# Moving the low-part subtractions of the FFN up-projection from VectorE to GpSimd in a four-layer hybrid trunk

## The chip, the cores and the metric

The kernel runs on one core of a Trainium2 chip. The metric is the device time of one execution in microseconds. The kernel is written instruction by instruction for each engine, with semaphores written out by hand, so what each engine does and in which order is exactly what the code says.

## The reference

512 frames of width 1024 get 16 learned meta tokens in front of them (528 positions) and pass through four layers. Each layer has one token mixer (latent attention, HGRN2, S5, retention in turn) and then a gated MLP with a causal convolution of width 3. Both are residual branches behind an RMSNorm. The part that the change touches is the MLP:

```python
def conv_glu_ffn(a, w_up, conv_w, conv_b, w_down):
    u = a @ w_up                                   # (528, 1024) @ (1024, 5632)
    u = lax.conv_general_dilated(u, conv_w[:, None, :], (1,), [(2, 0)],
        dimension_numbers=("NWC", "WIO", "NWC"), feature_group_count=u.shape[-1]) + conv_b
    gate, val = jnp.split(u, 2, axis=-1)           # two halves of 2816
    return (jax.nn.silu(gate) * val) @ w_down      # (528, 2816) @ (2816, 1024)
```

All data is float32.

## The kernel before

**Split products.** TensorE multiplies in a rounded 32-bit format. To keep float32 accuracy each operand is held as a high part (the rounded value) and a low part (the value minus its high part), and each product is three matmuls: high by high, high by low, low by high. This is `project` (L229 to L241).

**Weights.** All weights come as one stream of units, 128 partitions by 8 blocks of 128 columns (512 KB). The queue of SyncE loads unit u into slot u mod 4 of `raw`, once the low part of unit u-4 has been made (`load_unit`). ScalarE makes the high part into `wr` (`round_unit`, L208), once unit u-4 has been used by TensorE. Another engine then makes the low part, `wr` low = `raw` - `wr` high, 128x1024 (`split_unit`, L216), and increments `lo_ready`. TensorE waits for `lo_ready` before each unit. Weights are prepared `AHEAD` = 3 units ahead.

**The FFN stage of a layer** has an up part of 44 units and a down part of 24. It begins with the RMSNorm statistics (`norm_dve`, a chain of small operations whose last value TensorE spreads over the partitions at L260, copied by L327 to `rstd`). Meanwhile TensorE already works on the first two units. In the up part a unit gives one tile of 128 channels by 528 positions in PSUM. The gate tile and the value tile follow one another (`s` = 0 and 1). Two such tiles are called a pair here, and a pass of the loop holds two pairs (`j` = 0 and 1), so four units. For each tile VectorE runs L466 (scale by `rstd`, PSUM to SBUF) and then three convolution taps, each waiting for the one before: L475, L478, L481. After the gate tile ScalarE applies Silu (L523). After the value tile VectorE multiplies the two (L485, "hidden", into `scr[:, 3]`) and ScalarE rounds the product into `hid` (L526, "hi"). The low part of `hid` is L457, `low`.

**Who subtracts.** In the up part VectorE does both subtractions: `split_unit` behind each L466, and `low` one tile later. GpSimd waits at L553 through the whole up part. In the down parts and in the mixers GpSimd does the weight splits.

**The order on ScalarE** in the up part is written out by hand: `round_unit`, Silu, `round_unit`, hi, and so on, each in turn. The rounding for one unit therefore stands behind the Silu or the hi of an earlier tile.

**The down part** starts with units 44 to 46 of the stage, which the up part prepared. TensorE waits for the low parts of `hid` (`up_low`), tile 20 and 21 only in the third unit (`late`). The stage before the S5 mixer is special: VectorE runs the mixer's `setup` within the down part, and ScalarE's rounding of later weights stands behind `tail_hi_` and `tail_square_`, which wait for VectorE's residual add L505.

Of the kernel before, what the change touches and what calls it, by code (L numbers as in the profile page):

```python
# [20 lines left out]
F32 = mybir.dt.float32  # L21
F32R = mybir.dt.float32r
ALU = mybir.AluOpType
# [14 lines left out]
AHEAD = 3  # L38
# [14 lines left out]
KT = FFN // P  # L53
# [54 lines left out]
def trunk(nc, a, stages):  # L108
# [3 lines left out]
    first = SUBLAYERS.index(stages[0])  # L112
# [3 lines left out]
    with ctx:  # L116
        def sem(name):
            return ctx.enter_context(nc.semaphore(name))
# [19 lines left out]
        hid = sb("hid", [P, KT, 2, T], F32R)  # L138
# [5 lines left out]
        scr = sb("scr", [P, 4, T])  # L144
# [18 lines left out]
        lo_ready = sem("lo_ready")  # L163
# [13 lines left out]
        up_dve = Order(sem("up_dve"), [n for j in range(2) for n in  # L177
                                       [(n, j, s) for s in range(2) for n in ("tap0", "tap1", "conv")] + [("hidden", j)]])
        up_act = Order(sem("up_act"), [(n, j) for j in range(2) for n in ("silu", "hi")])
        up_low = Order(sem("up_low"), [("lo", j) for j in range(2)])  # L180
        pads = sem("pads")
        out_written = sem("out_written")
        def tile(g):
# [26 lines left out]
        def split_unit(pool, u0, i=0, per=0):  # L210

            if u0 >= n_units and not per:
                return
            s = u0 % RING
            pool.wait_ge(hi_ready, u0 + i * per + 1)
            pool.tensor_tensor(wr[:, s, 1].rearrange("p a b -> p (a b)"), raw[:, s, :],  # L216
                               wr[:, s, 0].rearrange("p a b -> p (a b)").bitcast(F32), ALU.subtract).then_inc(lo_ready, 1)
# [191 lines left out]
        def ffn_pe(pe, n, layer, u0, g0, last):  # L409
            x = split_tiles(xs, range(DT))  # L410
            ug, gg = u0, g0 + 1

            def up(s, i):
                pe.wait_ge(lo_ready, ug + s + 1 + i * 4)
                pe.wait_ge(tile_free, gg + s - 3 + i * 4)
                project(pe, tile(gg + s), (ug + s) % RING, 0, x, True, True, unit_done)

            first_tiles_pe(pe, n, u0, g0)
            for s in range(2, 4):
                up(s, 0)  # L420
            with pe.Fori(1, KT // 2) as i:
                for s in range(4):
                    up(s, i)
            ug, gg = u0 + 2 * KT, gg + 2 * KT


            end = (layer + 1) * (KT // 2) - 1
            pe.wait_ge(up_low.sem, up_low.done(("lo", 1), end - 1))
            late = {KT - 2 + j: (up_low.sem, up_low.done(("lo", j), end)) for j in range(2)}
            with pe.Fori(0, DT // 4) as i:  # L430
                for m in range(4):
                    pe.wait_ge(tile_free, gg + m - 3 + i * 4)
                    k0 = 0
                    for j, nb in enumerate(DOWN):
                        u = ug + 3 * m + j
                        pe.wait_ge(lo_ready, u + 1 + i * 12)
                        x, before = split_tiles(hid, range(k0, k0 + nb)), {k - k0: w for k, w in late.items()}
                        if last:
                            project_real(pe, flat(gg + m), u % RING, x, j == 0, j == 2, unit_done, before)
                        else:  # L440
                            project(pe, tile(gg + m), u % RING, 0, x, j == 0, j == 2, unit_done, before)
                        k0 += nb

        def ffn_dve(dve, n, layer, u0, g0, last):
            norm_dve(dve, n, g0)
            gg = g0 + 1
            R = layer * (KT // 2)
            dve.wait_ge(convp_landed, 16 * (layer + 1))
            dve.wait_ge(pads, 1)
            dve.wait_ge(lo_ready, u0 + AHEAD)  # L450

            def low(j, i, back):

                dve.wait_ge(up_act.sem, up_act.done(("hi", j), R + i - back))
                lo = hid[:, bass.ds(i * 2 + j - 2 * back, 1), 1].rearrange("p a b -> p (a b)")
                hi = hid[:, bass.ds(i * 2 + j - 2 * back, 1), 0].rearrange("p a b -> p (a b)")
                dve.tensor_tensor(lo, scr[:, 3], hi.bitcast(F32), ALU.subtract).then_inc(up_low.sem, up_low.one(("lo", j)))  # L457

            def turn(i, first):

                for j in range(2):
                    for s in range(2):
                        q = 2 * j + s
                        cp = lambda c, q=q: convp[:, bass.ds(q + 4 * i, 1), c]
                        dve.wait_ge(unit_done, u0 + q + 1 + i * 4)
                        dve.tensor_tensor(halves(ub[:, s, 2:]), tile(gg + q), halves(rstd[:]), ALU.mult)\  # L466
                           .then_inc(tile_free, 1)
                        if q or not first:
                            split_unit(dve, u0 + AHEAD + q - 1, i, 4)
                        if q == 2:  # L470
                            low(0, i, 0)
                        if q == 0 and not first:
                            low(1, i, 1)
                        dve.wait_ge(tile_free, gg + q + 1 + i * 4)
                        dve.tensor_scalar(scr[:, s], ub[:, s, 2:], cp(2), cp(3), ALU.mult, ALU.add)\  # L475
                           .then_inc(up_dve.sem, up_dve.one(("tap0", j, s)))
                        dve.wait_ge(up_dve.sem, up_dve.done(("tap0", j, s), R + i))
                        dve.scalar_tensor_tensor(scr[:, s], ub[:, s, 1:T + 1], cp(1), scr[:, s], ALU.mult, ALU.add)\  # L478
                           .then_inc(up_dve.sem, up_dve.one(("tap1", j, s)))
                        dve.wait_ge(up_dve.sem, up_dve.done(("tap1", j, s), R + i))  # L480
                        dve.scalar_tensor_tensor(scr[:, s], ub[:, s, 0:T], cp(0), scr[:, s], ALU.mult, ALU.add)\  # L481
                           .then_inc(up_dve.sem, up_dve.one(("conv", j, s)))
                    dve.wait_ge(up_dve.sem, up_dve.done(("conv", j, 1), R + i))
                    dve.wait_ge(up_act.sem, up_act.done(("silu", j), R + i))
                    dve.tensor_tensor(scr[:, 3], scr[:, 2], scr[:, 1], ALU.mult)\  # L485
                       .then_inc(up_dve.sem, up_dve.one(("hidden", j)))

            turn(0, True)
            with dve.Fori(1, KT // 2) as i:
                turn(i, False)  # L490
            split_unit(dve, u0 + 2 * KT + AHEAD - 1)
            low(1, KT // 2 - 1, 0)
            ug, gg = u0 + 2 * KT, gg + 2 * KT
            setup = setup_of(n + 1)
            if setup:
                setup[2](dve)
            dve.wait_ge(up_low.sem, up_low.done(("lo", 1), R + KT // 2 - 1))
            def down(m, i):
                dve.wait_ge(unit_done, ug + 3 * m + 3 + i * 12)
                if last:  # L500
                    hm = h[:, m + 4 * i, META:T]
                    dve.tensor_tensor(hm, flat(gg + m)[:, 0:SEQ], hm, ALU.add).then_inc(tile_free, 1)  # L502
                else:
                    hm = h[:, m + 4 * i].rearrange("p (a b) -> p a b", a=2)
                    dve.tensor_tensor(hm, tile(gg + m), hm, ALU.add).then_inc(tile_free, 1)  # L505
                    dve.wait_ge(tile_free, gg + m + 1 + i * 4)
                    tail_low_(dve, n + 1, m, i)
                    tail_sum_(dve, n + 1, m, i)
            for m in range(DT):
                down(m, 0)  # L510
                if setup:
                    setup[3](dve, m)
# [36 lines left out]
                tail_square_(act, n + 1, m)  # L549

        def ffn_pool(pool, n, layer, u0, g0, last):
            ug = u0 + 2 * KT
            pool.wait_ge(lo_ready, ug + AHEAD)  # L553
            if last:
                for u in range(ug + AHEAD, n_units):
                    split_unit(pool, u)
                return
            with pool.Fori(0, DT // 4) as i:
                for m in range(4):
                    for j in range(3):  # L560
                        split_unit(pool, ug + AHEAD + 3 * m + j, i, 12)
# [2168 lines left out]

        @block.gpsimd
        def _(pool):
            for u in range(3):
                split_unit(pool, u)
            for n, (kind, name, u0, g0) in enumerate(at):
                last = n == len(at) - 1 and not DEBUG
                if kind == "ffn":
                    ffn_pool(pool, n, int(name[3]) - layer0, u0, g0, last)
                else:
                    mixer[n]["pool"](pool)  # L2740
# [200 lines left out]
```

## Time and profile before

| | |
|---|---|
| median of 3 runs | 2960.99 us (2958.99 to 2964.18) |
| the profiled execution | 2958.99 us, span of its instructions 2957.2 us |
| mean granted TensorE clock | 0.979 of full |
| PE busy | 2831.5 us (96%) |
| PE weight loads busy | 2693.0 us (91%) |
| DVE (VectorE) busy | 1781.3 us (60%) |
| ACT (ScalarE) busy | 903.1 us (31%) |
| POOL (GpSimd) busy | 669.5 us (23%) |

Read the table with care: the busy shares are means over stages that have different limits. VectorE's share is far higher in the up parts than in the down parts, and GpSimd is idle in the first and busy in the second. What one engine is worth has to be read stage by stage.

### The profile page before, as it was taken

The page shows a single profiled execution, that of the slowest core. Times are in us where ns is not written, and L with a number is a line of the kernel's source. Part 1 is how long each engine was busy: PE and PEld are TensorE (multiplying, and loading weights), DVE is VectorE, ACT ScalarE, POOL GpSimd, SP SyncE. Part 2 cuts the span into 40 slices and gives each one's busy share as a digit, 9 for nine tenths or more (in the row PEclk, how much of TensorE's full clock was granted, in tenths as well). Part 3 has the DMA queues.
Part 4 walks back from the last instruction along what each step waited for, and adds up shares of the span by engine and source line. Part 5 has one row for each costly group of instructions (what it writes and reads, how often), then busy time and mean ns, then how long its engine had stood idle before and what let it go on. Part 6 is the DMA issues. An engine that isn't in the chain of part 4 may idle for free. (4 is left out here: it accounts for less than half of the span.)

```text
span 2957.2 us, 57416 instructions
## 1 busy us (share of the span) xinstructions
PE 2831.5 (96%) x23020; PEld 2693.0 (91%) x23020; DVE 1781.3 (60%) x2690; ACT 903.1 (31%) x1356; POOL 669.5 (23%) x328
## 2 busy tenths in 40 slices
PE   8999999998999799999878999999999999999999
PEld 7878999998888799999868999999988888899987
DVE  5444777614777657779797587741343635787730
ACT  4443322223333232222264322222112212322221
POOL 3111000143222220003532400024423334200033
PEclk9999999999999899999979999999999999999999
DMA  3101222332111122223300222233322122122232
GB/s 130 44 24 43 79 92 92 102 97 87 50 57 57 36 75 89 92 92 94 109 1 17 92 81 90 92 107 100 106 80 94 58 86 78 45 86 92 92 109 83
DMA packets 65555, 231.49 MB, mean 78 GB/s; under 512 B 8048, under 2 KB 8816, under 8 KB 64912
## 3 DMA queue, kind: packets, MB, share of 16 engines
q1 hardware_dynamic: 62784, 222.56, 23.4%
q10 hardware_dynamic: 2640, 7.02, 0.7%
q8 instruction: 102, 1.67, 0.2%
q14 instruction: 29, 0.24, 0.0%
HBM read 227.45 MB, written 2.10 MB: 78 GB/s over the span
## 5 line engine op out<-in xcount | busy, mean ns | idle before, releaser
L238 PE MATMUL ps<-xs,wr 128*128 128x264 f32 x12864 | 1578.8, 284 | 17.5 <-POOL wr L216 9.5
L238 PEld LDWEIGHTS ps<-xs,wr 128*128 128x128 f32 x12864 | 1563.4, 189 | 24.0 <-POOL wr L216 9.5
L216 POOL TENSOR_TENSOR wr<-raw,wr 128x1024 fp32r<-128x1024 f32 x240 | 586.6, 2449 | 2081.9 <-ACT wr L208 2081.4
L238 PE MATMUL ps<-hid,wr 128*128 128x264 f32 x5376 | 657.9, 285 | 11.7 <-POOL wr L216 4.7
L238 PEld LDWEIGHTS ps<-hid,wr 128*128 128x128 f32 x5376 | 654.9, 189 | 13.7 <-POOL wr L216 5.1
L208 ACT ACTIVATE wr<-raw 128x1024 fp32r<-128x1024 f32 x416 | 434.5, 1049 | 438.6 <-PE ps L238 360.0
L216 DVE TENSOR_TENSOR wr<-raw,wr 128x1024 fp32r<-128x1024 f32 x176 | 214.2, 1217 | 0.0
L466 DVE TENSOR_TENSOR ub<-ps,rstd 128x528 f32<-128x528 f32 x176 | 124.5, 707 | 145.4 <-PE ps L238 144.7
L526 ACT ACTIVATE hid<-scr 128x528 f32 x88 | 56.8, 645 | 382.3 <-DVE scr L485 382.3
L523 ACT ACTIVATE scr<-scr 128x528 f32<-128x528 f32 x88 | 56.9, 646 | 368.1 <-DVE scr L481 368.1
L478 DVE SCALAR_TENSOR_TENSOR scr<-ub,convp,scr 128x528 f32<-128x528 f32 x176 | 135.3, 769 | 24.7 <-DVE scr L475 19.8
L481 DVE SCALAR_TENSOR_TENSOR scr<-ub,convp,scr 128x528 f32<-128x528 f32 x176 | 135.3, 769 | 24.3 <-DVE scr L478 2.7
L505 DVE TENSOR_TENSOR h<-ps,h 128x528 f32<-128x528 f32 x24 | 17.0, 708 | 208.7 <-PE ps L238 208.4
L225 PE MATMUL ps<-hid,wr 128*128 128x512 f32 x528 | 122.2, 393 | 0.0
L225 PEld LDWEIGHTS ps<-hid,wr 128*128 128x128 f32 x528 | 99.1, 188 | 22.8
L1634 ACT ACTIVATE work<-work 128x528 f32<-128x528 f32 (+2 forms) x120 | 57.5, 517 | 169.7 <-DVE work L1515 78.5
L475 DVE TENSOR_SCALAR scr<-ub,convp 128x528 f32<-128x528 f32 x176 | 97.0, 551 | 0.1
L353 ACT ACTIVATE xs<-h,gains 128x528 fp32r<-128x528 f32 x56 | 40.9, 736 | 152.3 <-DVE h L505 75.1
L369 DVE SCALAR_TENSOR_TENSOR xs<-h,gains,xs 128x528 fp32r<-128x528 f32 x56 | 68.5, 1230 | 24.1 <-ACT xs L353 23.0
L502 DVE TENSOR_TENSOR h<-ps,h 128x512 f32<-128x512 f32 x8 | 5.5, 692 | 110.5 <-PE ps L225 110.5
L344 DVE TENSOR_TENSOR sqsum<-sqsum,scr 128x528 f32<-128x528 f32 x64 | 64.6, 1009 | 8.3 <-ACT scr L361 6.4
L485 DVE TENSOR_TENSOR scr<-scr 128x528 f32<-128x528 f32 x88 | 62.3, 708 | 8.8
(287 smaller groups left out, 2294.5 us busy)
## 6 DMA issues: line engine op xcount, KB each, us to landing
raw<-in_stream SPq DMA_DIRECT2D x416, 512.0 KB, 3.5
work<-in_ret_tab ACTq DMA_DIRECT2D x4, 1056.0 KB, 5.6
h<-in_h SPq DMA_DIRECT2D x8, 264.0 KB, 6.0
out<-h SPq DMA_DIRECT2D x8, 256.0 KB, 4.1
work<-in_s_b ACTq DMA_DIRECT2D x1, 512.0 KB, 3.5
work<-in_s_c ACTq DMA_DIRECT2D x1, 512.0 KB, 4.8
convp<-in_convp ACTq DMA_DIRECT2D x4, 88.0 KB, 2.2
work<-in_mla_tab ACTq DMA_DIRECT2D x1, 264.0 KB, 2.6
```

Of the source, the lines that this page charges most:

```text
L208: act.activation(wr[:, s, 0].rearrange("p a b -> p (a b)"), raw[:, s, :], ACT.Copy).then_inc(hi_ready, 1)
L216: pool.tensor_tensor(wr[:, s, 1].rearrange("p a b -> p (a b)"), raw[:, s, :], wr[:, s, 0].rearrange("p a b -> p (a b)").bitcast(F32), ALU. ...
L225: mm = pe.matmul(out[:, 0:SEQ], wr[:, slot, w, k], x[k][v][:, META:T], start=start and k == 0 and p == 0, stop=stop and k == len(x) - 1 an ...
L238: mm = pe.matmul(out[:, q], wr[:, slot, w, b0 + k], x[k][v][:, q * HALF:(q + 1) * HALF], start=start and k == 0 and p == 0, stop=stop and ...
L344: dve.tensor_tensor(sqsum[:], sqsum[:], scr[:, 2 + m % 2], ALU.add)\
L369: eng.scalar_tensor_tensor(xs[:, m + 4 * i, 1], h[:, m + 4 * i], gain_of(n, m, i), xs[:, m + 4 * i, 0].bitcast(F32), ALU.mult, ALU.subtrac ...
L466: dve.tensor_tensor(halves(ub[:, s, 2:]), tile(gg + q), halves(rstd[:]), ALU.mult)\
L475: dve.tensor_scalar(scr[:, s], ub[:, s, 2:], cp(2), cp(3), ALU.mult, ALU.add)\
L478: dve.scalar_tensor_tensor(scr[:, s], ub[:, s, 1:T + 1], cp(1), scr[:, s], ALU.mult, ALU.add)\
L481: dve.scalar_tensor_tensor(scr[:, s], ub[:, s, 0:T], cp(0), scr[:, s], ALU.mult, ALU.add)\
L485: dve.tensor_tensor(scr[:, 3], scr[:, 2], scr[:, 1], ALU.mult)\
L1634: act.activation(out, x, func, **kw).then_inc(o.sem, o.one(name))
```

## The change

In the four up parts the weight splits (44 units a layer, 128x1024) and the subtractions for `hid` (22 a layer, 128x528) go from VectorE to GpSimd. GpSimd's order in a pass of the loop is: split, split, low of `hid` for j = 0, split, split, low of `hid` for j = 1. VectorE gets one wait more: before it overwrites `scr[:, 3]` it waits until GpSimd has read the tile before. VectorE's loop loses its first pass written out apart, and GpSimd's wait at L553 goes.

```diff
-        up_low = Order(sem("up_low"), [("lo", j) for j in range(2)])
+        up_pool = Order(sem("up_pool"), [("lo", j) for j in range(2)], start=1)
...
         def ffn_dve(dve, n, layer, u0, g0, last):
...
-            dve.wait_ge(lo_ready, u0 + AHEAD)
-
-            def low(j, i, back):
-
-                dve.wait_ge(up_act.sem, up_act.done(("hi", j), R + i - back))
...
-                dve.tensor_tensor(lo, scr[:, 3], hi.bitcast(F32), ALU.subtract).then_inc(up_low.sem, up_low.one(("lo", j)))
-
-            def turn(i, first):
-
+            with dve.Fori(0, KT // 2) as i:
                 for j in range(2):
                     for s in range(2):
...
                         dve.tensor_tensor(halves(ub[:, s, 2:]), tile(gg + q), halves(rstd[:]), ALU.mult)\
                            .then_inc(tile_free, 1)
-                        if q or not first:
-                            split_unit(dve, u0 + AHEAD + q - 1, i, 4)
-                        if q == 2:
-                            low(0, i, 0)
-                        if q == 0 and not first:
-                            low(1, i, 1)
...
                     dve.wait_ge(up_act.sem, up_act.done(("silu", j), R + i))
+
+                    dve.wait_ge(up_pool.sem, up_pool.done(("lo", j), R + i) - 1)
                     dve.tensor_tensor(scr[:, 3], scr[:, 2], scr[:, 1], ALU.mult)\
                        .then_inc(up_dve.sem, up_dve.one(("hidden", j)))
-
-            turn(0, True)
-            with dve.Fori(1, KT // 2) as i:
-                turn(i, False)
-            split_unit(dve, u0 + 2 * KT + AHEAD - 1)
-            low(1, KT // 2 - 1, 0)
...
         def ffn_pool(pool, n, layer, u0, g0, last):
+            R = layer * (KT // 2)
+            with pool.Fori(0, KT // 2) as i:
+                for s in range(4):
+                    split_unit(pool, u0 + AHEAD + s, i, 4)
+                    j = s // 2
+                    if s % 2 == 1:
+                        pool.wait_ge(up_act.sem, up_act.done(("hi", j), R + i))
+                        lo = hid[:, bass.ds(i * 2 + j, 1), 1].rearrange("p a b -> p (a b)")
+                        hi = hid[:, bass.ds(i * 2 + j, 1), 0].rearrange("p a b -> p (a b)")
+                        pool.tensor_tensor(lo, scr[:, 3], hi.bitcast(F32), ALU.subtract)\
+                            .then_inc(up_pool.sem, up_pool.one(("lo", j)))
             ug = u0 + 2 * KT
-            pool.wait_ge(lo_ready, ug + AHEAD)
```

TensorE's waits on `up_low` become waits on `up_pool` at the same places.

## Rows read from the trace of the kernel before

**Rows 1.** Busy time by engine in the first layer's up part.

```profile
core 0: us, PE busy (x) PEld busy (x) DVE busy (x) ACT busy (x) POOL busy (x), PEclk, DMA share, GB/s
320.00:575.00 255.00, 255.00 (x2118) 255.00 (x2117) 198.90 (x265) 71.09 (x89) 4.14 (x2) 1.00 0.28 91
```

**Rows 2.** Timeline, one pair in the first up part: start, length, instruction, idle before.

```profile
505.31 0.65 ACT L523 ACTIVATE scr<-scr 128x528 f32<-128x528 f32 x1 [3.97 <-DVE scr L481]
505.86 1.04 ACT L208 ACTIVATE wr<-raw 128x1024 fp32r<-128x1024 f32 x1
506.30 0.71 DVE L466 TENSOR_TENSOR ub<-ps,rstd 128x528 f32<-128x528 f32 x1 [1.03 <-PE ps L238]
506.93 1.22 DVE L216 TENSOR_TENSOR wr<-raw,wr 128x1024 fp32r<-128x1024 f32 x1
508.06 0.55 DVE L475 TENSOR_SCALAR scr<-ub,convp 128x528 f32<-128x528 f32 x1
508.76 0.77 DVE L478 SCALAR_TENSOR_TENSOR scr<-ub,convp,scr 128x528 f32<-128x528 f32 x1 [0.15 <-DVE scr L475]
509.68 0.77 DVE L481 SCALAR_TENSOR_TENSOR scr<-ub,convp,scr 128x528 f32<-128x528 f32 x1
510.48 0.71 DVE L485 TENSOR_TENSOR scr<-scr 128x528 f32<-128x528 f32 x1
511.33 0.65 ACT L526 ACTIVATE hid<-scr 128x528 f32 x1 [4.43 <-DVE scr L485]
511.88 1.05 ACT L208 ACTIVATE wr<-raw 128x1024 fp32r<-128x1024 f32 x1
512.09 0.71 DVE L466 TENSOR_TENSOR ub<-ps,rstd 128x528 f32<-128x528 f32 x1 [0.90 <-PE ps L238]
...
513.85 0.70 DVE L457 TENSOR_TENSOR hid<-scr,hid 128x528 f32 x1
```

**Rows 3.** Timeline, the start of the first up part.

```profile
320.84 24.36 PE L238 MATMUL ps<-xs,wr 128*128 128x264 f32 x200
321.13 0.71 DVE L327 COPY rstd<-ps 128x528 f32<-128x528 f32 x1 [2.52 <-PE ps L260]
...
325.31 1.22 DVE L216 TENSOR_TENSOR wr<-raw,wr 128x1024 fp32r<-128x1024 f32 x1
...
337.65 0.71 DVE L485 TENSOR_TENSOR scr<-scr 128x528 f32<-128x528 f32 x1
338.49 0.71 DVE L466 TENSOR_TENSOR ub<-ps,rstd 128x528 f32<-128x528 f32 x1
```

**Rows 4.** Timeline of the retention stage, VectorE and GpSimd at work together.

```profile
2207.42 0.71 DVE L2460 TENSOR_TENSOR work<-work 128x528 f32<-128x528 f32 x1
2207.86 5.35 POOL L216 TENSOR_TENSOR wr<-raw,wr 128x1024 fp32r<-128x1024 f32 x2 [8.15 <-ACT wr L208]
2208.05 2.90 DVE L2461 TENSOR_TENSOR work<-work 128x528 f32<-128x528 f32 x1
...
2210.88 2.90 DVE L2462 TENSOR_TENSOR work<-work 128x528 f32<-128x528 f32 x1
...
2221.57 2.31 DVE L287 TENSOR_SCALAR ub<-ub 128x132 int32<-128x132 f32 x1
```

**Rows 5.** All instructions of four lines: count, duration ns min/median/max.

```profile
L216 POOL TENSOR_TENSOR wr<-raw,wr x240: 2341/2397/2945, 7.1 to 2935.2; 128x1024 fp32r<-128x1024 f32 x120
L2628 POOL TENSOR_TENSOR hid<-spare,hid x16: 1301/1330/2015, 2236.6 to 2552.6; 128x528 fp32r<-128x528 f32 x16
L369 DVE SCALAR_TENSOR_TENSOR xs<-h,gains,xs x56: 754/770/2901, 6.2 to 2579.5; 128x528 fp32r<-128x528 f32 x56
L505 DVE TENSOR_TENSOR h<-ps,h x24: 707/708/708, 580.2 to 2083.2; 128x528 f32<-128x528 f32 x24
```

**Rows 6.** Timeline, the second layer's down part with the S5 setup.

```profile
1330.41 63.82 PE L238 MATMUL ps<-hid,wr 128*128 128x264 f32 x528
...
1334.87 0.71 DVE L485 TENSOR_TENSOR scr<-scr 128x528 f32<-128x528 f32 x1
...
1337.57 4.67 DVE L1897 TENSOR_SCALAR ub<-ub 128x32 f32<-128x32 f32 x2 [0.23 <-DMA ub<-in_s_lam]
...
1393.55 0.71 DVE L505 TENSOR_TENSOR h<-ps,h 128x528 f32<-128x528 f32 x1
...
1398.62 49.56 PE L238 MATMUL ps<-hid,wr 128*128 128x264 f32 x396 [4.39 <-POOL wr L216]
```

More of the change, by code:

```diff
@@ L427, in ffn_pe @@
             end = (layer + 1) * (KT // 2) - 1
-            pe.wait_ge(up_low.sem, up_low.done(("lo", 1), end - 1))
-            late = {KT - 2 + j: (up_low.sem, up_low.done(("lo", j), end)) for j in range(2)}
+            pe.wait_ge(up_pool.sem, up_pool.done(("lo", 1), end - 1))
+            late = {KT - 2 + j: (up_pool.sem, up_pool.done(("lo", j), end)) for j in range(2)}
             with pe.Fori(0, DT // 4) as i:
@@ L449, in ffn_dve @@
             dve.wait_ge(pads, 1)
-            dve.wait_ge(lo_ready, u0 + AHEAD)
-            def low(j, i, back):
-                dve.wait_ge(up_act.sem, up_act.done(("hi", j), R + i - back))
-                lo = hid[:, bass.ds(i * 2 + j - 2 * back, 1), 1].rearrange("p a b -> p (a b)")
-                hi = hid[:, bass.ds(i * 2 + j - 2 * back, 1), 0].rearrange("p a b -> p (a b)")
-                dve.tensor_tensor(lo, scr[:, 3], hi.bitcast(F32), ALU.subtract).then_inc(up_low.sem, up_low.one(("lo", j)))
-            def turn(i, first):
+            with dve.Fori(0, KT // 2) as i:
                 for j in range(2):
@@ L496, in ffn_dve @@
                 setup[2](dve)
-            dve.wait_ge(up_low.sem, up_low.done(("lo", 1), R + KT // 2 - 1))
+            dve.wait_ge(up_pool.sem, up_pool.done(("lo", 1), R + KT // 2 - 1))
             def down(m, i):
@@ L2732, in _ @@
         def _(pool):
+            pool.sem_inc(up_pool.sem, 1)
             for u in range(3):
```

## The prediction

> **What bounds the kernel now.** I read the page first for the engines' shares, then the busy time by stretch. In the first up part TensorE is busy for all of 255.00 us, VectorE for 198.90 and GpSimd for 4.14 [rows 1]. The reader is to see that VectorE's heavy load costs nothing there: TensorE never waits. The three other up parts look the same. Then I read the timeline of one pair. L466 starts at 506.30 and 512.09 [rows 2], so TensorE gives a tile every 5.79 us and a pair every 11.58 us, and VectorE idles 1.03 and 0.90 us before L466. So no time is to be had in the up parts by relieving VectorE. The question is only what the new place of the work costs.
>
> **Start of a stage.** The up part does not begin in this calm state. TensorE is at unit 2 from 320.84, while VectorE finishes the copy of rstd at 321.84 [rows 3] and has two finished tiles in front of it. TensorE wants unit 3 at 320.84 + 5.79 = 326.63, unit 5 at 338.21, and so on. VectorE starts about two units behind, and before the change it catches up.
>
> **Removed.** Per unit 1.22 us (L216) and per pair 0.70 us (L457) leave VectorE [rows 2], so 3.14 us a pair and 4 x 22 x 3.14 = 276 us in all. TensorE was not waiting for them, so they are worth nothing by themselves.
>
> **Added on GpSimd.** A split takes 2.40 us there, and a subtraction of 128x528, at its nearest row L2628, 1.33 us [rows 5]. That is 6.13 us a pair of 11.58. By count it fits.
>
> **The collision.** The timeline of the retention stage shows what happens when both engines work out of SBUF. GpSimd's split becomes ready at 2207.86 while L2460 runs. L2461, a 0.71 us operation with both inputs in SBUF, follows at 2208.05 and takes 2.90. GpSimd's next split goes in behind it, and L2462 takes 2.90 as well [rows 4]. So each waits for the other in turn. L2460 ended at 2208.13 and L2461 at 2210.95, so a GpSimd split that falls on VectorE costs it 2.82 - 0.71 = 2.11 us; I take 2.10. The second split ends at 2207.86 + 5.35 = 2213.21, so a split that had to wait is done about 2.25 us after the VectorE operation in front of it. The same holds for a scalar_tensor_tensor (L369, 770 ns, at worst 2901) and for a tensor_scalar (L287 took 2.31 us for 132 columns). It does not hold for an operation that reads one input from PSUM: L505 took 707 to 708 ns in all 24 cases [rows 5]. So L466 is free, and L475, L478, L481 and L485 can be held up. The hold of the shorter subtraction I take as 1.33 - 0.30 = 1.03 us, the same 0.30 less than its length as 2.10 is less than 2.40.
>
> The rule in the Trainium skill, page "SBUF — State Buffer", section "Who interferes with whom", says that the one who comes second is fully blocked until the first instruction finishes. By that a split would cost 2.40 us and not 2.10. By that rule the sum below would grow by 0.9 us a pair, and the change would cost 113 us.
>
> **Schedule of a pair.** I follow the order of the code, with the gaps of rows 2: 0.15 us before L475, L478 and L481 in the loop (L478's row names it), 0.03 before L485, and an L466 that goes in 0.08 before its predecessor ends, as L216 does behind L466. Time 0 is the end of L485. ScalarE: hi starts 0.14 later and its rounding 0.69 later, ending at 1.73 [rows 2]. GpSimd needs 0.08 more.
> First tile: L466 -0.08 to 0.63; L475 0.78 to 1.33; the low of hid, ready at 0.87, enters at 1.33 and holds to 2.36; L478 ends at 2.36 + 0.80 = 3.16 (0.77 and 0.03 to begin). The split, ready at 1.81, enters at 3.16 and is done at 5.41. L481 ends at 3.16 + 2.10 + 0.80 = 6.06.
> Second tile, counted from there: Silu, rounding and 0.08 make the next split ready at 1.70. L466 to 0.63, L475 to 1.33, L478 1.48 to 2.25; the split enters at 2.25 and is done at 4.50; L481 ends at 2.25 + 2.90 = 5.15, L485 at 5.89.
> The pair takes 6.06 + 5.89 = 11.95 us. At the loop's return L466 starts 0.13 late instead of 0.08 early (338.49 behind 337.65 + 0.71 [rows 3]), so that pair takes 12.15. Two pairs take 24.10 us, and TensorE needs 23.16. The wait for the next weights closes the circle: the split stands behind ScalarE's rounding, this behind Silu or hi, these behind VectorE's taps, and these behind the split before. VectorE, which has tiles in stock, does not pause, so each of the three GpSimd operations falls on it. The drift is 0.94 us in two pairs.
>
> **Sum.** From 321.84 the same recurrences give the first hidden at 331.1. Unit 5's split is then done at 331.1 + 5.41 = 336.5, and TensorE wants it at 338.2: 1.7 us in hand. Unit 45 is twenty pairs later, 10 x 0.94 = 9.4, so TensorE is 9.4 - 1.7 = 7.7 us late. At the turn to the down part units 46 and 47 are split behind the last hidden: 10.56 against 10.48, and 11.95 + 4.6 = 16.55 against 15.63, together 1.0. That is 8.7 us a layer, 35 us for four.
> The second layer pays more. VectorE starts the S5 setup 7.16 us after TensorE's first down unit (1337.57 against 1330.41), and 2.0 us after L485 ends. The setup's chain sets the residual adds, these ScalarE's rounding, and that TensorE's pause of 4.39 us at 1398.62 [rows 6]. After the change the last L485 ends about 12.7 us after that start of the down part, the setup begins at 14.7, so 7.5 later; 1.5 of it is in the sum already. That is 6 us.
> The norm chain can be held once a layer by the first split, which now runs before L466 and not behind it. VectorE idled 2.52 us before L327 [rows 3], which covers one hold of 2.10. Without that cover it would be 4 x 2.1 = 8 us. I take 0.
> The added wait on GpSimd's low of the tile before costs nothing: it is fulfilled some 9 us earlier. Behind it only L485 and the next L466 are queued.
> The sum is +41 us. Against the profiled execution's own 2958.99 that gives 3000. The median of the runs shown lies 2.0 us higher, so 3002.
>
> **Bounds.** If the gaps of 0.15 us are hidden, the recurrences give 5.95 + 5.67 = 11.62 us a pair. Then only the turns and the setup cost: 4 x 1.0 + 6 = +10 us. If every L466 and L485 starts with a gap of 0.12, a pair takes some 12.45, two 24.9, a layer 17.4 - 1.7 + 1.0 = 16.7 us, all +73 us.
>
> **The rivals.**
> (A) The drift stays near zero, and only the turn and the later setup cost: +10 us, range +6 to +18. For it speaks that a pair needs only 0.4 us less. It decides below 11.75 us a pair.
> (B) The engines miss each other, and the time stays. By the same schedule a pair takes 7.2 us with no hold, so the forecast counts 4.9 us of holds. If they come to less than 4.0, VectorE gains 0.4 us a pair on TensorE and makes up its two units of delay within 22 pairs, as it does now. The setup then starts 1 to 2 us earlier, for L485 no longer stands behind a split. This gives -2 to 0 us, so 2960. Against it: the split becomes ready while L478 runs, in every pair.
> (C) Faster by more than 0.2%: there is no TensorE wait in an up part to take away, only the 4.39 us of rows 6.
> (D) Longer holds. If a hold lasts the whole GpSimd operation, 2.40 instead of 2.10 and 1.33 instead of 1.03, two pairs take 24.10 + 1.80 = 25.9 us, a layer 27.4 - 1.7 + 1.0 = 26.7 us late, and all comes to +113 us, 3074. Against it: L2461 took 2.90 and not 3.20 [rows 4]. The page named above would have it so.
>
> **Chances.** Forecast (+18 to +67 us) 0.55; A 0.20; B 0.08; C 0.02; D and what else goes over +67 0.15, of it 0.03 for the full length. A measurement tells 0.2% or about 6 us from no change. So faster 0.02, within 0.2% 0.08, slower 0.90. The range takes in A and most of the upper bound: 2970 to 3038.
>
> **What would show it.** In the profile after: L481 at a mean near 2.75 us and L478 near 1.2 instead of 0.77; L466 unchanged at 0.71 us and with no idle time before it; waits of TensorE on GpSimd's L216 in the later two thirds of each up part, some 0.9 us in two pairs; the S5 setup starting some 14 us after the down part. The prediction is wrong if L478 and L481 stay at 0.77 us, if L466 still waits for TensorE, or if the pair takes 11.58.

## The result and the profile after

The changed kernel takes 3010.19 us (median of 4, 3008.91 to 3018.26) against 2959.99 (median of 4). The ratio is 1.0163, with a 95% interval of 1.0149 to 1.0175. So it is slower by 50 us in these medians and by 48 by the ratio, which rests on 31 executions of the changed kernel; 41 were forecast. The profiled execution took 3008.26 us, 49.3 more than the one before.

The lines of the FFN moved: L466, L475, L478, L481 and L485 of before are L456, L459, L462, L465 and L471 of after. L457 became L541 on GpSimd. First the costliest groups of the page after (group, busy us, mean ns | idle before):

```profile
PE 2855.1 (95%) x23020; PEld 2699.8 (90%) x23020; DVE 1935.6 (64%) x2426; ACT 902.8 (30%) x1356; POOL 1310.1 (44%) x592
...
L216 POOL TENSOR_TENSOR wr<-raw,wr 128x1024 fp32r<-128x1024 f32 x416 | 1093.2, 2632 | 1269.3 <-ACT wr L208 1268.6
...
L465 DVE SCALAR_TENSOR_TENSOR scr<-ub,convp,scr 128x528 f32<-128x528 f32 x176 | 463.9, 2636 | 24.0 <-DVE scr L462 0.5
...
L462 DVE SCALAR_TENSOR_TENSOR scr<-ub,convp,scr 128x528 f32<-128x528 f32 x176 | 205.1, 1165 | 26.6 <-DVE scr L459 17.5
...
L456 DVE TENSOR_TENSOR ub<-ps,rstd 128x528 f32<-128x528 f32 x176 | 122.8, 697 | 0.9 <-DVE rstd L327 0.9
```

VectorE lost 276 us of subtractions and is nevertheless busy for 154 us more than before (1935.6 against 1781.3). Most of that 430 us is the longer taps: 176 x (1.87 + 0.40) = 399. L465 has a mean of 2636 ns, L462 1165; both were 769. L456, which reads PSUM, no longer waits for TensorE: VectorE is behind all the time. It did not get longer either, but in this kernel no GpSimd operation runs beside it, so whether it can be held is not shown here; the run with paired roundings below shows it.

The timeline of one pair in the first up part of after, to be read against [rows 2]:

```profile
334.12 0.71 DVE L471 TENSOR_TENSOR scr<-scr 128x528 f32<-128x528 f32 x1
334.75 0.70 DVE L456 TENSOR_TENSOR ub<-ps,rstd 128x528 f32<-128x528 f32 x1
334.97 0.65 ACT L506 ACTIVATE hid<-scr 128x528 f32 x1 [4.55 <-DVE scr L471]
335.52 1.04 ACT L208 ACTIVATE wr<-raw 128x1024 fp32r<-128x1024 f32 x1
335.72 0.56 DVE L459 TENSOR_SCALAR scr<-ub,convp 128x528 f32<-128x528 f32 x1 [0.27 <-DVE ub L456]
335.90 1.55 POOL L541 TENSOR_TENSOR hid<-scr,hid 128x528 f32 x1 [2.47 <-ACT hid L506]
336.43 1.59 DVE L462 SCALAR_TENSOR_TENSOR scr<-ub,convp,scr 128x528 f32<-128x528 f32 x1 [0.16 <-DVE scr L459]
337.42 2.86 POOL L216 TENSOR_TENSOR wr<-raw,wr 128x1024 fp32r<-128x1024 f32 x1
338.15 2.69 DVE L465 SCALAR_TENSOR_TENSOR scr<-ub,convp,scr 128x528 f32<-128x528 f32 x1
340.77 0.69 DVE L456 TENSOR_TENSOR ub<-ps,rstd 128x528 f32<-128x528 f32 x1
...
341.73 0.56 DVE L459 TENSOR_SCALAR scr<-ub,convp 128x528 f32<-128x528 f32 x1 [0.27 <-DVE ub L456]
342.45 0.77 DVE L462 SCALAR_TENSOR_TENSOR scr<-ub,convp,scr 128x528 f32<-128x528 f32 x1 [0.16 <-DVE scr L459]
342.56 2.91 POOL L216 TENSOR_TENSOR wr<-raw,wr 128x1024 fp32r<-128x1024 f32 x1 [2.28 <-ACT wr L208]
343.35 2.69 DVE L465 SCALAR_TENSOR_TENSOR scr<-ub,convp,scr 128x528 f32<-128x528 f32 x1
346.16 0.71 DVE L471 TENSOR_TENSOR scr<-scr 128x528 f32<-128x528 f32 x1
```

The three GpSimd operations each fall on a tap: L541 on L462, each L216 on an L465. L465 takes 2.69 instead of 0.77 us, a hold of 1.92; L462 takes 1.59, a hold of 0.82. The pair takes 346.16 - 334.12 = 12.04 us, and TensorE needs 11.58. TensorE's own timeline shows when it notices, in the first up part and then in the second:

```profile
324.16 64.16 PE L238 MATMUL ps<-xs,wr 128*128 128x264 f32 x528
388.51 11.84 PE L238 MATMUL ps<-xs,wr 128*128 128x264 f32 x96 [0.19 <-POOL wr L216]
400.55 11.87 PE L238 MATMUL ps<-xs,wr 128*128 128x264 f32 x96 [0.20 <-POOL wr L216]
...
574.77 16.59 PE L238 MATMUL ps<-hid,wr 128*128 128x264 f32 x132
592.16 8.12 PE L238 MATMUL ps<-hid,wr 128*128 128x264 f32 x65 [0.80 <-POOL wr L216]
```

```profile
1307.66 11.86 PE L238 MATMUL ps<-xs,wr 128*128 128x264 f32 x96 [0.29 <-POOL wr L216]
1319.78 11.84 PE L238 MATMUL ps<-xs,wr 128*128 128x264 f32 x96 [0.26 <-POOL wr L216]
```

The first eleven units run without a listed wait (528 matmuls, 48 a unit). Taken one by one, unit 11 is the first that starts late (5.95 us behind unit 10 instead of 5.79), and from unit 13 on a wait is listed in every pair. Read it with care: the bracket shows 0.19 us, but the pairs start 12.03 us apart, so 0.45 us is lost. A matmul is recorded with 0.28 us and the next one normally starts 0.12 us behind its start, so 0.16 us of each such loss is covered by the recorded end of the matmul before; 0.10 more is the second matmul behind the wait, which starts 0.22 us after the first. For the same reason the total of TensorE's waits for GpSimd's L216 rose only from 14.2 us (3 waits) to 37.6 us (76 waits), which is less than what the up parts lost.

Where the 49.2 us of span went, from the starts of the stages on TensorE in the two timelines (us, before and after):

| stretch | before | after | more |
|---|---|---|---|
| first mixer, to the first FFN unit | 307.87 | 311.19 | 3.3 |
| four up parts | 256.10, 256.09, 257.03, 256.09 | 263.58, 265.45, 266.35, 265.82 | 7.5, 9.4, 9.3, 9.7 = 35.9 |
| second down part and S5 | 368.22 | 375.98 | 7.8 |
| the other down parts with what follows | 510.35, 620.10, 125.35 | 509.69, 621.13, 127.21 | -0.7, 1.0, 1.9 = 2.2 |

In the second down part of after the setup starts late, and TensorE pauses twice. First VectorE's setup, and ScalarE's and GpSimd's work that ends the first pause, then TensorE:

```profile
1365.56 4.25 DVE L1887 TENSOR_SCALAR ub<-ub 128x32 f32<-128x32 f32 x2 [2.87 <-DMA ub<-in_s_lam]
...
1400.75 2.93 ACT L208 ACTIVATE wr<-raw 128x1024 fp32r<-128x1024 f32 x3
1401.86 7.07 POOL L216 TENSOR_TENSOR wr<-raw,wr 128x1024 fp32r<-128x1024 f32 x3 [14.01 <-ACT wr L208]
```

```profile
1349.91 5.95 PE L238 MATMUL ps<-hid,wr 128*128 128x264 f32 x48
1356.07 10.57 PE L238 MATMUL ps<-hid,wr 128*128 128x264 f32 x84 [0.21 <-POOL wr L216]
1367.47 32.09 PE L238 MATMUL ps<-hid,wr 128*128 128x264 f32 x264 [0.83 <-POOL wr L216]
1404.32 18.14 PE L238 MATMUL ps<-hid,wr 128*128 128x264 f32 x132 [4.76 <-POOL wr L216]
1425.87 49.61 PE L238 MATMUL ps<-hid,wr 128*128 128x264 f32 x396 [3.41 <-POOL wr L216]
```

The setup starts 15.65 us after the down part (1365.56 against 1349.91), where it was 7.16 [rows 6]. The pause of 4.39 us is still there with 4.76, the turn costs 0.21 + 0.83, and a second pause of 3.41 us has come. With a last wait of 0.32 they are 9.53 us, 4.8 more than the 4.72 of before. The matmuls between the waits fill 132.6 us instead of 129.6; the 132 behind the first pause take 18.14 instead of about 15.9, in a stretch (1400 to 1425) with a granted clock of 0.86. From the setup's start to L251, the first matmul behind the down part, are 128.7 us, and 129.4 before: what VectorE does behind the late start takes as long as it did.

### The profile page after: what moved, and what is told of

It reads as the page before. It is cut to its first block and busy times, and to the rows that moved or that the text cites. A ratio compares the mean times of both kernels' runs of the same rounds, so it can differ in the third digit from the quotient of the medians.

```text
span 3006.4 us, 57896 instructions
## 1 busy us (share of the span) xinstructions
PE 2855.1 (95%) x23020; PEld 2699.8 (90%) x23020; DVE 1935.6 (64%) x2426; ACT 902.8 (30%) x1356; POOL 1310.1 (44%) x592
## 5 line engine op out<-in xcount | busy, mean ns | idle before, releaser
L216 POOL TENSOR_TENSOR wr<-raw,wr 128x1024 fp32r<-128x1024 f32 x416 | 1093.2, 2632 | 1269.3 <-ACT wr L208 1268.6
L238 PE MATMUL ps<-xs,wr 128*128 128x264 f32 x12864 | 1596.6, 285 | 34.4 <-POOL wr L216 26.2
L465 DVE SCALAR_TENSOR_TENSOR scr<-ub,convp,scr 128x528 f32<-128x528 f32 x176 | 463.9, 2636 | 24.0 <-DVE scr L462 0.5
L541 POOL TENSOR_TENSOR hid<-scr,hid 128x528 f32 x88 | 137.2, 1559 | 222.6 <-ACT hid L506 222.6
L462 DVE SCALAR_TENSOR_TENSOR scr<-ub,convp,scr 128x528 f32<-128x528 f32 x176 | 205.1, 1165 | 26.6 <-DVE scr L459 17.5
L485 DVE TENSOR_TENSOR h<-ps,h 128x528 f32<-128x528 f32 x24 | 17.0, 707 | 193.2 <-PE ps L238 192.9
L459 DVE TENSOR_SCALAR scr<-ub,convp 128x528 f32<-128x528 f32 x176 | 97.6, 555 | 48.0 <-DVE ub L456 48.0
L456 DVE TENSOR_TENSOR ub<-ps,rstd 128x528 f32<-128x528 f32 x176 | 122.8, 697 | 0.9 <-DVE rstd L327 0.9
L482 DVE TENSOR_TENSOR h<-ps,h 128x512 f32<-128x512 f32 x8 | 5.5, 691 | 106.5 <-PE ps L225 106.5
L471 DVE TENSOR_TENSOR scr<-scr 128x528 f32<-128x528 f32 x88 | 62.3, 708 | 17.5 <-DVE scr L465 14.7
```

The lines of the kernel that those rows point to most:

```text
L238: mm = pe.matmul(out[:, q], wr[:, slot, w, b0 + k], x[k][v][:, q * HALF:(q + 1) * HALF], start=start and k == 0 and p == 0, stop=stop and ...
L541: pool.tensor_tensor(lo, scr[:, 3], hi.bitcast(F32), ALU.subtract)\
```

## The experiments

Two theories stood against the prediction's circle of holds. By the first the new wait of VectorE on GpSimd's low costs the time. By the second the splits are only late on GpSimd because they are longer there (2.40 against 1.22 us), and VectorE is not harmed.

**Splits alone.** The weight splits move, the low of `hid` stays on VectorE, and no wait is added.

```diff
+            with pool.Fori(0, KT // 2) as i:
+                for s in range(4):
+                    split_unit(pool, u0 + AHEAD + s, i, 4)
```

> Only the weight splits go to GpSimd; the low part of hid stays on VectorE. Theory H (GpSimd's operations hold VectorE's taps for 2.1 us each, and VectorE's pair is then longer than TensorE's 11.58 us): the hold of the 128x528 subtraction goes, but its 0.6 us comes back to VectorE, so a pair takes 12.0 us and the time is within 10 us of the changed kernel, 2998 to 3012 us. Rival L (GpSimd is only slow: a split lands 1.2 us later and no hold matters): also about the changed kernel's 3010. Rival W (the added wait before L471 or the lost unrolled first pass of VectorE's loop costs the time): this kernel has neither, so 2960.

It took 2985.96 us, ratio 1.0096 (1.0077 to 1.0115). Here L478 is the third tap. Part of its timeline on VectorE:

```profile
505.64 0.71 DVE L482 TENSOR_TENSOR scr<-scr 128x528 f32<-128x528 f32 x1
...
508.73 2.67 DVE L475 SCALAR_TENSOR_TENSOR scr<-ub,convp,scr 128x528 f32<-128x528 f32 x1 [0.15 <-DVE scr L472]
...
514.81 2.67 DVE L478 SCALAR_TENSOR_TENSOR scr<-ub,convp,scr 128x528 f32<-128x528 f32 x1
517.52 0.71 DVE L482 TENSOR_TENSOR scr<-scr 128x528 f32<-128x528 f32 x1
```

This pair takes 517.52 - 505.64 = 11.88 us, 0.3 over TensorE's 11.58. The others take 11.8 to 11.9 in the first layer and some 11.9 to 12.0 in the three others, against 12.03 and 12.12 with the lows moved too. Two holds of 1.90 us are enough for a loss, although nothing waits for GpSimd's low here. The time was expected at 2998 to 3012 and came out lower.

The splits alone are about half of the 50 us, but not in the same places. Of the 27.8 us by which this profiled execution is longer, only 11.5 lie in the four up parts, where the change of both has 35.9. Another 12.4 lie in the second down part with S5, 7.9 of them ahead of L251: the last L482 ends late there, and the setup starts 16.4 us behind the down part's start at 1336.61.

```profile
1353.01 3.56 DVE L1895 TENSOR_SCALAR ub<-ub 128x32 f32<-128x32 f32 x2 [1.56 <-DMA ub<-in_s_lam]
```

So this run shows that the splits' holds cost time in both places; it is no measure of how the 50 us divide between splits and lows.

**Lows alone.** Only the subtraction for `hid` moves, with the added wait.

> Only the low part of hid goes to GpSimd, with the wait that the change adds; the splits stay on VectorE. Theory H: VectorE needs 2 x 4.6 us a pair and one hold of 0.8 to 1.0, some 10.3 us, under 11.58, so it makes up its two units of delay and the time is that of before, 2955 to 2965 us. Rival L: the same, 2960. Rival W (the added wait costs): near the changed kernel, 3000 us or more.

It took 2960.77 us, ratio 1.0003 (0.9994 to 1.0013). The wait costs nothing, and the hold (it falls on VectorE's split in 84 of 176 cases; its mean goes from 1217 to 1591 ns) goes into idle time that VectorE still has: L459, the scaling there, waits 117.5 us for TensorE. The first rival is out.

**Half splits.** The kernel after with GpSimd's split cut to four of the eight blocks; the low parts of the other four blocks are left out.

```diff
-                    split_unit(pool, u0 + AHEAD + s, i, 4)
+                    half_unit(pool, u0 + AHEAD + s, i, 4)
...
+            pool.tensor_tensor(wr[:, s, 1, 0:4].rearrange("p a b -> p (a b)"), raw[:, s, 0:512],
+                               wr[:, s, 0, 0:4].rearrange("p a b -> p (a b)").bitcast(F32), ALU.subtract).then_inc(lo_ready, 1)
```

> The changed kernel, with GpSimd's splits in the up parts cut to 4 of 8 blocks (128x512); the low parts of the other four blocks of these weights are left out. Theory H: a split takes some 1.3 us and holds 1.0, a pair takes 7.4 + 0.8 + 2 x 1.0 = 10.3 us, VectorE catches up, and the time is that of before within 6 us, with TensorE's waits on GpSimd's splits in the up parts gone. Rival L: half of the delay goes too, 2985 or less. Rival W: 3010, unchanged.

It took 2959.6 us, ratio 1.0003 (0.9993 to 1.0012). From its timeline:

```profile
333.09 1.83 POOL L223 TENSOR_TENSOR wr<-raw,wr 128x512 fp32r<-128x512 f32 x1 [13.35 <-ACT wr L208]
333.91 1.57 DVE L472 SCALAR_TENSOR_TENSOR scr<-ub,convp,scr 128x528 f32<-128x528 f32 x1
```

The hold is now 1.57 - 0.77 = 0.80 us. GpSimd's order is the one of the kernel after, the length alone differs, and the whole loss is gone: each of the four up parts takes what it took before. The loss hangs on the length of GpSimd's operation. This by itself does not tell a hold from mere lateness.

**Reads without a dependence.** The kernel before, and on GpSimd a subtraction of a constant from itself, 128x1024, beside every unit, whose result nobody uses. The weights' low parts are still made by VectorE at once. The subtraction writes into the last tile of `hid`, so ScalarE's hi got a wait for one of the subtractions of the pass before; no wait of ScalarE for GpSimd is listed in this trace, so it cost nothing.

```diff
+                    pool.wait_ge(hi_ready, u0 + AHEAD + s + 1 + i * 4)
...
+                    pool.tensor_tensor(out, src, src, ALU.subtract).then_inc(extra, 1)
```

> The kernel before, all work of the up parts on VectorE as it was, and GpSimd runs in addition a 128x1024 subtraction of constants (ones minus ones, both read from SBUF) for 40 units of each up part; nobody needs its result. Theory H: each holds VectorE 2.1 us, so a pair takes 9.4 + 4.2 = 13.6 us instead of 11.58; 20 pairs x 2.0 x 4 layers = 160 us, so 3080 to 3130 us. Rival L (no hold matters, only where the split is made and how long it takes): 2960, as before.

It took 3030.08 us, ratio 1.0241 (1.0219 to 1.0262). From its timeline:

```profile
432.37 2.16 POOL L560 TENSOR_TENSOR hid<-ones 128x1024 fp32r<-128x1024 f32 x1 [4.18 <-ACT wr L209]
432.69 2.13 DVE L476 TENSOR_SCALAR scr<-ub,convp 128x528 f32<-128x528 f32 x1
...
438.44 2.18 POOL L560 TENSOR_TENSOR hid<-ones 128x1024 fp32r<-128x1024 f32 x1 [3.91 <-ACT wr L209]
438.53 4.74 PE L239 MATMUL ps<-xs,wr 128*128 128x264 f32 x37 [0.19 <-DVE wr L217]
439.02 2.16 DVE L479 SCALAR_TENSOR_TENSOR scr<-ub,convp,scr 128x528 f32<-128x528 f32 x1 [0.15 <-DVE scr L476]
```

In the up parts TensorE now waits for VectorE (L217), and for nothing that GpSimd makes, and they hold 71 of the 73 us by which this profiled execution is longer. Two holds a pair, 2.13 - 0.55 = 1.58 and 2.16 - 0.77 = 1.39 us, make it 12.42 us long. So the hold on VectorE is enough for such a loss, without any lateness on GpSimd. In the kernel after both are there, but VectorE waits there for no other engine (0.9 us in all before L456), so its own pair of 12.03 us sets the pace. The expected 3080 to 3130 was too high, since it had full holds; here VectorE's tap comes 0.3 to 0.6 us after GpSimd's start and stands only for what is left, and this subtraction is about 0.2 us shorter than a split.

**Writes alone.** The same with a memset of 128x1024 in place of the subtraction, which reads nothing.

> As e8_extra_reads, but GpSimd's additional operation is a memset of 128x1024, which writes and reads nothing. If VectorE's taps are held through the second read of SBUF, the scalar_tensor_tensor taps stay at 0.77 us, only the tensor_scalar tap may be held, and the time is 2956 to 2975 us. If any GpSimd operation holds them, a memset of some 1 us costs 0.7 to 1 us each and the time is 2965 to 3000 us, with the taps' mean above 0.9 us.

It took 2960.22 us, ratio 0.9997 (0.9986 to 1.0007). Two groups of its page, and two rows from the start of the first up part:

```profile
L217 DVE TENSOR_TENSOR wr<-raw,wr 128x1024 fp32r<-128x1024 f32 x176 | 214.2, 1217 | 0.0
...
L476 DVE TENSOR_SCALAR scr<-ub,convp 128x528 f32<-128x528 f32 x176 | 109.5, 622 | 0.1
```

```profile
330.23 1.26 DVE L476 TENSOR_SCALAR scr<-ub,convp 128x528 f32<-128x528 f32 x1
330.25 0.95 POOL L560 MEMSET hid<- 128x1024 f32 x1 [12.98 <-ACT wr L209]
```

In the calm part of the loop each memset lies beside VectorE's split L217 (429.72 beside 429.69, for one), and L217 keeps its 1217 ns. Where VectorE is behind, at the start of an up part, the memset meets the first tap, and that takes 1.26 instead of 0.55 us. So a tensor_tensor with two SBUF inputs is not held by a GpSimd operation that only writes; the first tap, a tensor_scalar, is. Whether the second and third taps are free beside a write is not shown: no memset ran beside one.

The Trainium skill, page "SBUF — State Buffer", section "Who interferes with whom", says that a VectorE instruction with two SBUF inputs contends with a GpSimd instruction that reads SBUF and not with one that only writes, and that tensor_scalar can enter a mode that contends. The traces agree: 1217 ns beside a write, 1.26 us for the tensor_scalar.

**The old code in the second layer.** The kernel after, with the second up part as before.

```diff
+            if layer == 1:
...
+                            if q or not first:
+                                split_unit(dve, u0 + AHEAD + q - 1, i, 4)
```

> The changed kernel, but in the second layer (the one whose down part holds the S5 setup) both subtractions stay on VectorE as before. By the profiles of before and after, the second FFN and the S5 stage together took 624.3 and 641.4 us, 17.1 more, of 49 in all; the three others 6.8 to 11.6 each. If the second layer pays more because the late end of VectorE's part moves the setup, this kernel takes 3010 - 17 = 2993 us (2989 to 2997). If the four layers pay alike, 3010 - 12 = 2998 or more.

It took 2993.5 us, as expected: 34 over the kernel before as executed with it, so 16 less than the 50 of the kernel after. The 9.4 us of the second up part and the 7.8 behind it make 17.1, and in this trace both are back to 0.1 us. The setup starts 7.2 us behind its down part again (1347.74 against 1340.51).

**Roundings in pairs.** The kernel after, ScalarE making both roundings of a pair ahead of Silu. This cuts the circle: the second split no longer stands behind Silu.

```diff
-                    round_unit(act, u0 + AHEAD + s, i, 4)
+                    if s % 2 == 0:
+                        for k in range(2):
+                            round_unit(act, u0 + AHEAD + s + k, i, 4)
```

> The changed kernel with only ScalarE's order altered: both roundings of a pair come ahead of Silu. GpSimd then has low of hid, split, split in a row; the second split goes in behind L465 and runs under L456, which is never held, so it costs VectorE some 1.4 us and not 2.1. By the same schedule a pair takes 11.2 us, under TensorE's 11.58: VectorE catches up and the time is 2956 to 2972. If only the number and length of GpSimd's operations counted, 3010 as before it.

It took 2969.78 us, ratio 1.0035 (1.0021 to 1.0049). Of its timeline:

```profile
330.12 0.71 DVE L471 TENSOR_TENSOR scr<-scr 128x528 f32<-128x528 f32 x1
...
333.42 5.70 POOL L216 TENSOR_TENSOR wr<-raw,wr 128x1024 fp32r<-128x1024 f32 x2
334.16 2.69 DVE L465 SCALAR_TENSOR_TENSOR scr<-ub,convp,scr 128x528 f32<-128x528 f32 x1
...
336.77 0.69 DVE L456 TENSOR_TENSOR ub<-ps,rstd 128x528 f32<-128x528 f32 x1
...
337.74 1.67 DVE L459 TENSOR_SCALAR scr<-ub,convp 128x528 f32<-128x528 f32 x1 [0.27 <-DVE ub L456]
...
341.36 0.71 DVE L471 TENSOR_TENSOR scr<-scr 128x528 f32<-128x528 f32 x1
```

```profile
322.07 243.29 PE L238 MATMUL ps<-xs,wr 128*128 128x264 f32 x2016
```

The two splits now run back to back. The second one overlaps L456, which reads PSUM and is not held: in this trace 74 of the 176 L456 run beside GpSimd and take 0.69 to 0.70 us, as the others do. So only 1.12 us of the split falls on L459. Most pairs take 11.24 us, and 11.3 in the later layers. VectorE just catches up (L456 waits for TensorE only 3 times), and TensorE runs 2016 matmuls of the up part without a wait. The same work on the same engines, in another order, wins 40 of the 50 us back. Some 10 remain.

**What is left.** Two edits tried for it: ScalarE's roundings of the second down part each one step earlier, on the kernel before (the diff) and, with the last rounding left where it was, on the one with paired roundings.

```diff
-                if not setup or m >= 3:
+                if not setup:
                     rounds(m)
-                if setup and m == 1:
-                    rounds(2)
+                elif m >= 1:
+                    rounds(m + 1) if m + 1 < DT else None
```

> The kernel before, with one order altered in the second layer's down part: ScalarE rounds the weights for tiles 4 to 7 one tile earlier, ahead of tail_hi. That takes away the 4.39 and 0.33 us that TensorE waited there. VectorE's chain is ahead of TensorE only in the last tile, so up to 4.7 us come back: 2955 to 2960 us, ratio 0.9984 to 1.000. If VectorE's setup chain itself sets the end of this part, nothing is gained.

> The order of e5_round_pairs and that of e6_before_early_rounds together on the changed kernel. If both do what they should, TensorE is fed in the up parts and the 4.7 us in the second down part are won: 2952 to 2966 us. If VectorE ends its up part late by a tile or more, the setup starts later and 2 to 6 us of it are lost again.

On the kernel before it gave 2957.93 us, ratio 0.9992 (0.9982 to 1.0002). TensorE's pause is gone, and most of it is given back behind it (TensorE's next two rows):

```profile
1336.28 127.47 PE L238 MATMUL ps<-hid,wr 128*128 128x264 f32 x1056
1470.30 0.67 PE L251 MATMUL ps<-sqsum,ones 128*32 128x132 f32 x8 [6.55 <-DVE sqsum L344]
```

L251 waits 6.55 us for VectorE's sums, where it waited 2.30 before; from the start of the down part to L251 are 134.0 us instead of 136.6. The kernel gained at most a little: VectorE, not the weights, now ends this stage. On the paired kernel it gave 2967.67, ratio 1.0033 (1.0014 to 1.0051), no clear gain either.

**The norm chain.** With paired roundings TensorE waits 13.3 us (7 times) at L260 for the statistics, 9.3 (3 times) before. The last kernel lets GpSimd's first split of an up part wait for them.

```diff
+            pool.wait_ge(norm_dve_done.sem, norm_dve_done.done(("n", LAST), n))
```

> e5_round_pairs, and GpSimd's first split of each up part waits until the norm chain on VectorE is done. In e5's profile TensorE waited 0.33, 0.32, 0.89 and 2.19 us at L260 for that chain where it had waited 0 before the four FFN stages. If these holds are what is left of e5's loss of some 10 us, 3 to 4 us come back: 2963 to 2967 us. If e5's rest comes from somewhere else, the time stays near 2970.

It took 2964.14 us (2962.6 before), ratio 1.0023 (1.0005 to 1.004), and TensorE's waits at L260 are back at 9.6 us. The profiled executions show what the chain had cost: with paired roundings alone the four up parts take 0.6, 0.6, 1.2 and 2.5 us more than before, 4.9 in all, and with the wait each takes what it took before. The executions of this kernel scatter from 2955 to 2979, and no version was found that beats the kernel before.

## Why the prediction was right, and where its size was off

**What bounds the kernel.** TensorE did, in the up parts, and VectorE's relief brought nothing: shown by the result.

**The collision.** It happens at the three forecast places of a pair, and L456 keeps its time. The means were forecast near 2.75 and 1.2 us, and are 2.64 and 1.17. Rivals B (the engines miss each other) and C (faster) fell. The median of the 176 L465 is 2679 ns, so it is held in nearly every case. Rival A needed a pair below 11.75 us, and fell with 12.03. That an operation reading PSUM goes free was right but not read from rows that show it: none of the 24 L505 of [rows 5] ran beside GpSimd. In the kernel before, L387 (`h` from PSUM) is the one that did, three times, at 0.69 to 0.71 us; the paired roundings show it for L456.

**The pair.** Forecast 11.95, and 12.15 at the loop's return, so 12.05 in the mean. Measured 12.03 in the first layer, but by errors that cancel. The three holds are each 0.08 to 0.09 us shorter end to end than assumed: L462's end to L465's end is 2.82 us and not 2.90, because the 0.13 us gap between dependent taps runs inside the hold. Against it, L459 starts 0.27 us behind L456 and not 0.15. In the kernel before L216 stood between them and covered this wait, so [rows 2] could not show it; the forecast took the gap of L478 for it. Twice 0.12 more, and 0.09 before L471, eat the 0.25 of the holds. The late return does not exist: the 0.13 us of [rows 3] stood where VectorE entered its loop behind the pass written apart, and in the kernel after L456 always starts 0.08 us before L471 ends.

**The drift.** This is the term that was mis-sized. Forecast were 7.7 us in each up part, 31 in all; measured were 7.5 in the first and 9.3 to 9.7 in the three others, 35.9 in all. There the pair takes 12.12 us, since L471 starts 0.23 us behind L465 and not 0.12. In the kernel before the same gap was 0.12 in the second layer and 0.03 in the first, and TensorE's calm pace hid it. Why it differs between layers stays open. The reserve was smaller than forecast too: the first L471 ends 9.67 us behind L327 and not 9.3, and unit 5's split was done 1.33 us before the unit began. As 0.13 us always lie between a split and its unit, 1.2 us were in hand and not 1.7; at 0.90 in two pairs they last to unit 10, and unit 11 is the first late one. With so small a lack, 0.5 us in 12, a gap of 0.1 us is a fifth of it: that is why the range had to be wide, and in the first layer the size came out by errors that cancel.

**The turn.** Forecast 1.0 us; in the second layer 0.21 + 0.83 = 1.04, in the first 0.80.

**The setup.** Forecast 14.7 us after the down part's start, measured 15.65, because the setup's first operation waited 2.87 us behind L471 for a DMA, where 2.0 were allowed. The forecast lengthened the one pause by 6 us. In fact the pause stayed (4.76), a second one of 3.41 came, and about 3 us went with the matmuls' own time, most of it in the stretch at a clock of 0.86. Price and cause were right, the form was not: 7.8 us with the turn against 7.0. The run with the old second layer confirms that the late end of this up part is the cause. That the path to the end of the stage runs through the setup fits the 128.7 us of after and 129.4 of before from its start to L251, but was not tested by itself.

**The norm chain.** Taken as 0. From the first FFN unit to unit 2 TensorE takes 12.97 us before and after in the first two layers (324.16 - 311.19 after), and 0.36 us more in the fourth only. The forecast's cover held here; with paired roundings the same term is 4.9 us.

**What the sum left out.** 3.3 of the 49.2 us arise ahead of any changed instruction. In the 12 profiled executions of all kernels the first FFN unit starts between 306.70 and 314.94 us, though that code is the same in all; from 250 to 275 us the granted clock was 0.73 in after and 0.86 in before. This is scatter of one execution and no effect of the change. So 8.4 us more than forecast are 5.1 in the up parts and 3.3 of this; the rest is 10.0 against 10. That this agrees so well is partly luck, as its parts are off by up to 2 us: 7.8 for the second layer against 7.0, and -0.7, 1.0 and 1.9 for the three others, where each turn was put at 1.0.

**Full blocking.** Rival D, and the rule of the Trainium skill on page "SBUF — State Buffer", "Who interferes with whom", have the second one blocked for the whole of the first instruction. By it a tap would take 0.77 + 2.40 = 3.17 us; 2.69 were measured, and 1.59 beside the low of 1.33, so 80% and 62% of the other's length. The split ends at 340.28 and L465 0.56 us later: L465 does end behind it, but 0.21 of its own 0.77 us lie inside the hold. Counted from its own recorded start at 338.15, a block until the split's end would have given 2.13 + 0.77 = 2.90 us. So one does stand for the other, for nearly all of its time, at a lower price than its whole length.

**Open:** what is left of the paired kernels. Of the 12.7 us by which the profiled one is longer, 4.9 are the norm chain in the up parts, which the last run removed. Some 9 lie in the S5 mixer behind L251, whose code is unchanged and which took 240.6 us up to the third FFN against 231.6 before, at a granted clock of 0.80 from 1530 to 1580 us against 0.85. With the norm wait added the same stretch took 232.9, so this part varies from execution to execution, and whether the change has a share in it is not shown.

## What to carry to other kernels

Moving work to an idle engine is free only if its operands' path is free too: look for a stretch of the trace in which both engines work, take the hold from it, and follow one period of the joint schedule in order, operation by operation, instead of adding busy times. When a period lacks less than 5%, gaps of 0.1 us decide, so look for each gap in a place where nothing covers it. And if such work must be moved, put the long operations where the other engine reads PSUM or waits anyway: the order of two roundings was worth 40 us here.

## What the hardware showed beyond the prediction

A GpSimd operation that becomes ready during a VectorE tap (L216, recorded from 337.42, 2.86 us) leaves that tap alone and holds the next one: it ends 2.26 us after the tap's end at 338.02, close to the 2.40 of a split by itself. So the rows read as the two engines taking turns, as L2461 and L2462 did with the two splits of [rows 4]. A write-only GpSimd operation (0.95 us) leaves a two-input tensor_tensor at 1217 ns and holds a tensor_scalar from 0.55 to 1.26 us. GpSimd's subtraction of 128x1024 takes 2.16 to 2.18 us from one broadcast constant and about 2.40 from the weights (two buffers). And a listed wait of TensorE can be less than half of a loss: 0.19 us listed stood for 0.45, as the matmul before it is recorded 0.16 us beyond the point where the next could start, and the second matmul behind the wait came 0.10 us late.
